# Relative position bias shifted on VectorE and GpSimd instead of through DRAM

### Which function is being tuned?

```python
def _band_bias(rel_bias):
    qi = jnp.arange(CHUNK, dtype=jnp.int32)[:, None]
    kn = jnp.arange(WINDOW, dtype=jnp.int32)[None, :]
    rel = kn - (WINDOW_CHUNKS - 1) * CHUNK - qi
    b = rel_bias.astype(jnp.float32)[_t5_bucket(rel)]
    return jnp.transpose(b, (2, 0, 1)).reshape(N_KV_HEADS, GQA_GROUP, CHUNK, WINDOW)
...
bias = _band_bias(rel_bias)
for l in range(DEPTH):
    h = _rmsnorm(x, norm_mix[l])
    z = h @ w_in[l]                       # q | k | v | pool channels
    a = window_sink_attention(q, k, v, attn_sink[l], bias)   # softmax(q k / 8 + bias), with a sink
    m = multiscale_pool(p, pool_w[l], pool_scale[l])
    x = x + jnp.concatenate([a, m], axis=-1) @ w_o[l]
    h = _rmsnorm(x, norm_ffn[l])
    x = x + (jax.nn.silu(h @ w_gate[l]) * (h @ w_up[l])) @ w_down[l]
return _rmsnorm(x, norm_final)
```

### Which lines change?

The store to DRAM and the eight shifted loads are gone. VectorE shifts each partition's row in place by its own distance (63 - query), in six steps of 32, 16, 8, 4, 2 and 1: partition p takes a step if the bit of its distance is set, which a mask column in `tabs` says. GpSimd then makes the tile `bias` from the shifted rows, adding NEG for keys before the sequence. The rest is unchanged.

```diff
--- before.py
+++ after.py
@@ -33,8 +33,8 @@
 REL = CH + WIN - 1
 BAND = 112
 
-STEP = 8
-BIAS_ROWS = CH // STEP + STEP - 1
+
+SHIFTS = (32, 16, 8, 4, 2, 1)
 BANK = 512
 HALF = BANK // 2
 
@@ -75,7 +75,8 @@
 C_ABSENT = C_FINAL + KT
 C_REL = C_ABSENT + 2
 C_ONEHOT = C_REL + NQ
-C_IDENT = C_ONEHOT + REL + 1
+C_SHIFT = C_ONEHOT + REL + 1
+C_IDENT = C_SHIFT + len(SHIFTS)
 N_TABS = C_IDENT + P
 
 
@@ -106,6 +107,12 @@
     return m
 
 
+def moved_rows():
+
+    distance = CH - 1 - np.arange(P) % CH
+    return np.stack([distance // shift % 2 for shift in SHIFTS], axis=1).astype(np.int32).view(np.float32)
+
+
 def absent_keys(core):
     return np.tile(np.array([[NEG if core - g <= 0 else 0 for g in range(2)]], np.float32), (P, 1))
 
@@ -137,8 +144,6 @@
         pool_d = work[:, 0:BANK].rearrange("p (w t) -> p w t", w=NG)
         z_q = work[:, 2 * BANK:3 * BANK]
         bias_rows = work[:, 3 * BANK:3 * BANK + NT * REL].rearrange("p (j r) -> p j r", j=NT)
-        bias_by_key = work[:, 4 * BANK + HALF:5 * BANK + HALF].rearrange("p (j k) -> p j k", j=NT)
-        bias_dram = nc.dram_tensor("bias_scratch", (2 * BIAS_ROWS * NT * REL,), F32)
         score = work[:, 0:2 * BANK].rearrange("p (g j k) -> p g j k", g=2, j=NT)
         prob = work[:, 2 * BANK:4 * BANK].rearrange("p (g j k) -> p g j k", g=2, j=NT)
         probT = work[:, 4 * BANK:6 * BANK].rearrange("p (g n) -> p g n", g=2)
@@ -164,6 +169,7 @@
         absent = tabs[:, C_ABSENT:C_ABSENT + 2]
         rel_small = tabs[0:NB, C_REL:C_REL + NQ]
         onehot = tabs[0:NB, C_ONEHOT:C_ONEHOT + REL]
+        shifted_rows = tabs[:, C_SHIFT:C_SHIFT + len(SHIFTS)].bitcast(mybir.dt.uint32)
         ident = tabs[:, C_IDENT:C_IDENT + P]
         fold = sb("fold", [P, P])
         neg_sink = sb("neg_sink", [P, L * NT])
@@ -223,8 +229,7 @@
         neg_sink_ready = sem("neg_sink_ready")
         bias_gathered = sem("bias_gathered")
         bias_rows_ready = sem("bias_rows_ready")
-        bias_stored = sem("bias_stored")
-        bias_loaded = sem("bias_loaded")
+        bias_moved = sem("bias_moved")
         bias_ready = sem("bias_ready")
         xT_squared = sem("xT_squared")
         tiles_added = sem("tiles_added")
@@ -404,19 +409,6 @@
             a.wait_ge(bias_gathered, 1)
             a.activation(bias_rows.rearrange("p (v j) r -> p v j r", v=2),
                          banks[:, 4:6, :].rearrange("p v (j r) -> p v j r", j=2)[:, :, :, 0:REL], ACT.Copy).then_inc(bias_rows_ready, 1)
-            a.wait_ge(bias_rows_ready, 1)
-            for h in range(2):
-                rows = bias_dram.ap().rearrange("(h q n) -> h q n", h=2, q=BIAS_ROWS)[h]
-                a.dma_start(rows, bias_rows[h * CH:h * CH + BIAS_ROWS, :, :].rearrange("p j r -> p (j r)")).then_inc(bias_stored, 16)
-            a.wait_ge(bias_stored, 32)
-            row = NT * REL
-            for h in range(2):
-                for j in range(NT):
-
-                    shifted = bass.AP(bias_dram, h * BIAS_ROWS * row + j * REL + CH - 1,
-                                      [[row - STEP, CH // STEP], [row - 1, STEP], [1, WIN]])
-                    a.dma_start(bias_by_key[h * CH:(h + 1) * CH, j, :], shifted).then_inc(bias_loaded, 16)
-
             a.wait_ge(squares_summed, 1)
             a.activation(rms[:, 0:1], b[6][:, 0:1], ACT.Sqrt, bias=eps[:, 0:1])
             a.activation(rms[:, EXT:EXT + 1], b[6][:, 1:2], ACT.Sqrt, bias=eps[:, 0:1]).then_inc(rms_ready, 1)
@@ -548,6 +540,13 @@
             g_.memset(pool_rows[CH:3 * P // 4, :], 0.0).then_inc(pool_cleared, 1)
             g_.wait_ge(pool_cleared, 1)
             g_.memset(pool_rows[3 * P // 4:BAND, :], 0.0).then_inc(pool_cleared, 1)
+            g_.wait_ge(pool_cleared, 2)
+            g_.wait_ge(tabs_loaded, 16)
+            g_.wait_ge(bias_moved, len(SHIFTS))
+            for g in range(2):
+                g_.tensor_copy(bias[:, g, :, 0:CH], bias_rows[:, :, CH:WIN]).then_inc(bias_ready, 1)
+                g_.tensor_tensor(bias[:, g, :, CH:], bias_rows[:, :, 0:CH],
+                                 absent[:, g:g + 1].unsqueeze(2).to_broadcast([P, NT, CH]), ALU.add).then_inc(bias_ready, 1)
             for n in range(GU0, NP):
                 g_.wait_ge(hi_ready, split_count(n))
                 g_.tensor_tensor(w_lo[:, place(n), LO_DVE:], piece(n)[:, LO_DVE:],
@@ -632,10 +631,15 @@
             v.wait_ge(rms_ready, 1)
             v.reciprocal(rstd[:, EXT:EXT + 1], rms[:, EXT:EXT + 1])
             v.reciprocal(rstd[:, 0:1], rms[:, 0:1]).then_inc(rstd_ready, 1)
-            v.wait_ge(bias_loaded, 2 * NT * 16)
-            for g in range(2):
-                v.tensor_copy(bias[:, g, :, 0:CH], bias_by_key[:, :, CH:]).then_inc(bias_ready, 1)
-                v.tensor_scalar(bias[:, g, :, CH:], bias_by_key[:, :, 0:CH], absent[:, g:g + 1], None, ALU.add).then_inc(bias_ready, 1)
+
+            v.wait_ge(bias_rows_ready, 1)
+            width = REL
+            for i, shift in enumerate(SHIFTS):
+                width -= shift
+                if i:
+                    v.wait_ge(bias_moved, i)
+                v.copy_predicated(bias_rows[:, :, 0:width], shifted_rows[:, i:i + 1].unsqueeze(2).to_broadcast([P, NT, width]),
+                                  bias_rows[:, :, shift:shift + width]).then_inc(bias_moved, 1)
 
             v.wait_ge(piece_done, P2)
             v.wait_ge(rstd_ready, 1)
@@ -1110,7 +1114,7 @@
         pools = pool_matrices(core).reshape(P, -1)
         own_inputs = {
             "xT": transposed(np.concatenate([own, previous, older])),
-            "tabs": np.ascontiguousarray(np.concatenate([cols, absent_keys(core), on_all_rows(buckets), np.eye(P, dtype=np.float32)], axis=1)),
+            "tabs": np.ascontiguousarray(np.concatenate([cols, absent_keys(core), on_all_rows(buckets), moved_rows(), np.eye(P, dtype=np.float32)], axis=1)),
             "pool_own": np.ascontiguousarray(pools[0:CH]),
             "pool_older": np.ascontiguousarray(pools[BAND:]),
         }
```

### Where does the old version spend its time?

How to read it: one execution, slowest core, us unless ns; L and a number is a source line. 1 busy time by engine, 2 the same in 40 slices (tenths; PEclk the granted TensorE clock), 3 DMA queues, 4 the chain that set the end, 5 groups by cost and what they waited for, 6 DMA issues and landing times.

```text
span 309.6 us, 3426 instructions; the slowest of 8 cores (304.1 to 309.6 us)
## 1 busy us (share of the span) xinstructions
PE 247.2 (80%) x1342; PEld 163.2 (53%) x1342; DVE 126.7 (41%) x154; ACT 112.8 (36%) x165; POOL 96.5 (31%) x41
## 2 busy tenths in 40 slices
PE   0899000889979999999989999998799987675674
PEld 0535000455438888888867774652466645443432
DVE  0500002127295999999959983031211110100001
ACT  1201000246668877787759701035311110120002
POOL 1000000001383999999959990000000000000000
PEclk9999755699999999999999999999999999999979
DMA  7999999910029999999999999999999999999991
GB/s 182 312 312 345 336 340 346 331 62 0 1 90 309 319 343 330 313 335 344 350 339 346 347 345 305 349 343 315 328 335 344 348 337 351 337 322 339 278 355 38
DMA packets 14315, 90.59 MB, mean 293 GB/s; under 512 B 1646, under 2 KB 2286, under 8 KB 4060
## 3 DMA queue, kind: packets, MB, share of 16 engines
q1 hardware_dynamic: 13440, 89.69, 86.5%
q10 hardware_dynamic: 860, 0.68, 0.9%
HBM read 90.01 MB, written 0.35 MB: 292 GB/s over the span
## 4 chain that ended last, share of the span: by engine, by line
PE 38%; DMA 34%; DVE 20%; ACT 3%; ACTq 2%; issue 1%
DVE w_lo L560 14%; DMA late<-in_w_gu 11%; DMA raw<-in_w_dn 10%; PE banks L818 9%; DMA work<-bias_scratch 9%; PE banks L783 5%; PE banks L791 5%; PE banks L774 3%; PE banks L762 3%; PE banks L840 2%; DMA bias_scratch<-work 2%; DMA tabs<-in_tabs 2%; PE banks L809 2%; PE banks L850 2%; ACT w_hi L382 2%; DVE work L689 1%
## 5 line engine op out<-in xcount | busy, mean ns | idle before, releaser
L553 POOL TENSOR_TENSOR w_lo<-raw,w_hi 128x640 fp32r<-128x640 f32 x33 | 95.1, 2918 | 89.0 <-ACT w_hi L382 89.0
L560 DVE TENSOR_TENSOR w_lo<-raw,w_hi 128x1408 fp32r<-128x1408 f32 x33 | 77.2, 2372 | 11.7 <-ACT w_hi L382 11.6
L382 ACT ACTIVATE w_hi<-raw 128x2048 fp32r<-128x2048 f32 x33 | 62.5, 1914 | 7.1 <-PE banks L791 5.0
L783 PE MATMUL banks<-late,x_own 128*64 128x256 f32 x208 | 24.2, 382 | 4.0 <-DMA late<-in_w_gu 3.2
L791 PE MATMUL banks<-w_hi,x_hi 128*128 128x512 f32 x88 | 24.6, 401 | 0.9 <-ACT x_hi L458 0.9
L791 PE MATMUL banks<-w_hi,x_lo 128*128 128x512 f32 x88 | 23.6, 390 | 0.0
L791 PE MATMUL banks<-w_lo,x_hi 128*128 128x512 f32 x88 | 23.6, 390 | 0.0
L783 PE MATMUL banks<-raw,x_own 128*64 128x256 f32 x176 | 20.8, 383 | 2.5 <-DMA raw<-in_w_gu 2.5
L762 PE MATMUL banks<-late,xg 128*128 128x512 f32 (+1 forms) x48 | 21.7, 604 | 0.3 <-DMA late<-in_w_in 0.3
L783 PEld LDWEIGHTS banks<-late,x_own 128*64 128x64 f32 x208 | 14.9, 137 | 11.4 <-issue 2.8
L875 PE MATMUL banks<-tabs,z 128*128 128x128 f32 x2 | 0.7, 434 | 24.8 <-DVE z L644 24.8
(11 more groups left out here) (174 smaller groups left out, 288.3 us busy)
## 6 DMA issues: line engine op xcount, KB each, us to landing
raw<-in_w_gu SPq DMA_DIRECT2D x31, 1024.0 KB, 32.3
late<-in_w_gu SPq DMA_DIRECT2D x13, 1024.0 KB, 31.4
raw<-in_w_dn SPq DMA_DIRECT2D x11, 1024.0 KB, 15.1
late<-in_w_dn SPq DMA_DIRECT2D x7, 1024.0 KB, 33.2
late<-in_w_in SPq DMA_DIRECT2D x5, 1024.0 KB, 16.0
raw<-in_w_o SPq DMA_DIRECT2D x5, 1024.0 KB, 12.9
raw<-in_w_in SPq DMA_DIRECT2D x5, 1024.0 KB, 11.8
late<-in_w_o SPq DMA_DIRECT2D x3, 1024.0 KB, 26.2
```

The source lines that it names most:

```text
L382: a.activation(w_hi[:, place(n), :], piece(n), ACT.Copy).then_inc(hi_ready, 1)
L553: g_.tensor_tensor(w_lo[:, place(n), LO_DVE:], piece(n)[:, LO_DVE:], w_hi[:, place(n), LO_DVE:].bitcast(F32), ALU.subtract).then_inc(lo_po ...
L560: v.tensor_tensor(w_lo[:, place(n), 0:LO_DVE], piece(n)[:, 0:LO_DVE], w_hi[:, place(n), 0:LO_DVE].bitcast(F32), ALU.subtract).then_inc(lo_ ...
L783: mm = pe.matmul(into[h * CH:(h + 1) * CH, 0:HALF], x_own[:, k0 + k, 0:CH], piece(n)[:, k * BANK + h * HALF:k * BANK + (h + 1) * HALF], st ...
```

### What were the times without the change?

| | |
|---|---|
| time, median of 3 runs | 313.69 us (312.16 to 313.95) |
| profiled execution, its own time | 311.55 us |
| its span, slowest core (core 0) | 309.6 us |
| spans of the 8 cores | 304.1 to 309.6 us, mean granted clock 0.947 to 0.957 |
| busy share of the span | TensorE 80%, VectorE 41%, ScalarE 36%, GpSimd 31% |
| DMA | 90.59 MB, weight queue 86.5% of the 16 engines' span |
| chain that ended last | TensorE 38%, DMA 34%, VectorE 20%, ScalarE 3% |
| of it, DMA work<-bias_scratch and bias_scratch<-work | 9% and 2% |
| GpSimd subtraction, 128x640, mean | 2918 ns |
| DMA GB/s in slices 8 to 12 of 40 (7.74 us each) | 331, 62, 0, 1, 90 |

### What happened to the run time?

Change in run time: -8.6%.

The changed kernel takes 288.4 us in the median of 4 runs (285.75 to 292.63), the kernel before 312.93 us (312.06 to 313.95). The ratio is 0.9142, with a 95% interval of 0.9095 to 0.9188: 8.6% less time, or 26.8 us of the 312.93. The ratio leaves out disturbed runs, in which the cores of one die had a lower clock (two of the four); that is why it gives about 286 us and not the median.

A forecast was written before the change was run, and what follows sets the result against it. The prediction took the bias round trip over DRAM to hold the first layer; savings of 24.8 us (gap) and 2 us (clock) were capped by the weight stream: 313.7 - 25.5 = 288 us, range 284 to 293.

The forecast's parts named there:

- The gap: First layer: TensorE idles 24.82 us after its third weight piece, awaiting scaled z from VectorE; removing this saves 24.8 us.
- ScalarE's issues held the square roots back: First layer: sums of squares ready at 19.3 us, roots run at 25.32; without the issues, reciprocals done near 20.
- The predicated copies: VectorE, first layer: six copies, 3,299 elements, about 4.2 us, or 8 if slow, ending before 30.3 us.
- GpSimd's tile: GpSimd, first layer: four operations of 256 elements take about 5 us and are needed only some 10 us later.
- The clock: TensorE, 5.9 us stretch behind the gap: clock 0.66; without the gap it should take 3.9, 2 us less.
- The cap by the weight stream: Weight stream, buffers full near 63 us: becomes the limit, so only its hole of about 25 us can be closed.
- The rest shifts as a whole: Remainder of the kernel: a stream at 97 to 94% of the DMA engines, shifts as a whole.

### Why was the prediction right, and the step of it that was not?

The forecast was 288 us (284 to 293) against 313.7 us; measured were 288.4 us, ratio 0.9142.

The main cause, shown by runs: TensorE's gap of 24.82 us was the wait of VectorE for a round trip over DRAM (the eight loads landed 27.78 us after the last issue), which stood in VectorE's program ahead of the scaling of z. The work in between needed no bias. With only the order changed, and all transfers kept, the gap closed, and the time fell to 295.34 us beside 310.45 us. With the in-place shifts, and the transfers put back beside them without a reader, the kernel took 288.81 us, and on the one core where the late square roots opened no gap the time from the start of TensorE's second weight piece to the split feed-forward was 45.91 us, beside 45.90 without the transfers: it was the wait, not the traffic. The Trainium skill, in "DMA: Bandwidth & Descriptors", section "Rules for kernel authors", gives the same advice: issue the DMA early, compute, and wait on its semaphore late. Here the order alone brought 17.5 of the 26.85 us by which that length became shorter.

Below, the stage is that same length, up to the first product of the split feed-forward, and the rest is what follows it.

- **The gap, 24.8 us.** Right. TensorE had idled from 30.3 to 55.1 us; in the changed kernel it goes on at 31.12 us with no gap behind its third weight piece.
- **ScalarE's issues held the square roots back.** Right, and needed: the roots ran at 25.3 us before and at 20.2 after. With the transfers put back on ScalarE beside the shifts they ran at 26.2, and the same six copies opened a gap of 1.48 us.
- **The predicated copies, about 4.2 us, hidden.** They took 4.91 us for 3,300 elements per partition (the prediction's 3,299 is one short). The term was 0.7 us too small, at no cost: z was ready 3.8 us before TensorE wanted it, and with the copies done three times (14.78 us) only 6.09 us showed as a gap.
- **GpSimd's tile, about 5 us, wanted 10 us later.** It took 1.95 us (25.88 to 27.83) and was wanted at 43.3. The size was wrong by more than double: it was scaled from two-input subtractions, most of which ran beside VectorE's, while two of the four operations are copies, at 0.40 us each, and the other two took 0.61 us each. Nothing hangs on it. With the tile made by VectorE instead, TensorE reached the feed-forward after the same 45.90 us.
- **The clock, 2 us.** Right. The eight matmuls and two transposes behind the gap took 5.38 and 0.66 us before, at a granted clock of 0.66, and 3.60 and 0.44 us after, at 1.00; over the eight cores this term is 1.5 to 2.8 us. The Trainium skill's "TensorE: Matmul & The Clock Gate", Part 1, names the two levels, 1.2 GHz when idle and 2.4 GHz when busy; the rows agree, with 5.38 against 3.60 us where part of the eight still ran at the lower one.
- **The cap by the weight stream, 25.5 us instead of the sum of 26.8.** The prediction said that without the gap the stream becomes the limit, because only its own hole of about 25 us, from full buffers at 63 us to 88.4, could be closed. This step failed in its mechanism. The stage became 26.85 us shorter (72.75 to 45.90), the uncapped sum, and on each of the eight cores it became shorter by that core's own gap and slower clock, to within 0.05 us. The rest did not grow by the 1.3 us that the cap would have cost, as far as its scatter lets one say: 217.6 and 217.5 us on the slowest cores, 215.6 and 216.2 in the mean of the eight, and 215.1 with the tile made by VectorE. The prediction took the hole as ending when TensorE frees a buffer, at 88.4 us. But data flow again only 2.6 us later, at 91 us, so the hole was about 27 us long and could not cap a sum of 26.8; in the changed kernel, where the buffers were full some 1.5 us sooner, about 3 us of it are left on the slowest core (33 GB/s from 62 to 64 us, data again from 65), and the stream was still waiting for TensorE there. That the forecast for the time was hit all the same is partly luck: the capped sum gave 288, which is the median of 288.4, while the ratio gives a gain of 26.8 us (interval 25.4 to 28.3) and 286 us. The time alone could not tell 25.5 from 26.8.
- **The rest shifts as a whole.** Right, to about 1 us: 217.6 us before, 217.5 with the change, 217.6 with only the order changed and 218.0 with the copies tripled, while the stage differs by up to 27 us. The single cores of these traces lie between 213.6 and 218.0 us.

The stretches of the kernel before in which the stream stops and starts (core 0; the last two columns are DMA share and GB/s):

```profile
62.00:64.00 2.00, 2.00 (x11) 1.28 (x10) 0.69 (x1) 0.00 (x0) 0.00 (x0) 1.00 0.49 201
64.00:66.00 2.00, 2.00 (x6) 0.82 (x5) 0.00 (x0) 0.00 (x0) 0.00 (x0) 1.00 0.07 29
...
88.40:91.00 2.60, 1.27 (x9) 0.83 (x8) 2.45 (x4) 0.00 (x0) 2.60 (x2) 1.00 0.01 3
91.00:92.00 1.00, 0.06 (x2) 0.07 (x1) 0.90 (x3) 0.81 (x2) 1.00 (x1) 1.00 0.87 319
```

Not tried: why eight loads of 32 KB take 27.78 us to land beside a weight stream that holds the DMA engines at 99%. Whether they would be fast with an idle stream stays open.

### What carries over to other kernels?

Read a wait at the place where it stands in its engine's program, and ask which of the instructions behind it need it: here a load that was wanted at 43 us held up work that was ready at 26. A long gap on TensorE costs its length plus the slower clock behind it (24.8 + 2.0 us here, 6.1 + 1.5 us with the copies tripled), while the gap of 1.48 us cost its length alone. And before capping a gain by another resource, see who waits for whom at the point of contact: a stream whose buffers are full is waiting, and it moves forward with its consumer, plus its own restart time.

### What was not expected of the hardware?

GpSimd's two-input work shows two speeds. Its additions for the bias took 609 ns for 256 elements, 2.4 ns each, while its subtractions of 640 elements took 2917 ns, 4.6 ns each, most of them while VectorE subtracts from SBUF too; the shortest, 1531 ns, comes to 2.4 ns again. By form on GpSimd in the changed kernel (busy us, mean ns), then the subtractions' least, median and greatest up to 75 us:

```profile
L552 POOL TENSOR_TENSOR w_lo<-raw,w_hi 128x640 fp32r<-128x640 f32 x33 | 95.2, 2917 | 37.3 <-ACT w_hi L387 37.3
L548 POOL TENSOR_TENSOR bias<-work,tabs 128x256 f32<-128x256 f32 x2 | 1.2, 609 | 0.0
...
L552 POOL TENSOR_TENSOR w_lo<-raw,w_hi x6: 1531/2982/3016, 50.3 to 74.6; 128x640 fp32r<-128x640 f32 x6
```

Where the two engines start together, GpSimd's time is close to the sum of the two and not its own slowed by half: here VectorE was done after 1.63 us and then idle, and GpSimd took 2.98, near 1.63 + 1.53.

```profile
50.26 1.63 DVE L559 TENSOR_TENSOR w_lo<-raw,w_hi 128x1408 fp32r<-128x1408 f32 x1 [0.70 <-ACT w_hi L387]
...
50.30 2.98 POOL L552 TENSOR_TENSOR w_lo<-raw,w_hi 128x640 fp32r<-128x640 f32 x1 [22.47 <-ACT w_hi L387]
```

The Trainium skill says in "GPSIMD Engine Reference", section "Key points", that GpSimd shares its SBUF interfaces with VectorE and contends with instructions of two SBUF inputs; the numbers agree with it, though no run here took VectorE's part away.

The lower clock came once without a long gap. In the changed kernel with the transfers put back beside the shifts, TensorE had idled 1.33 and 0.94 us ahead of the feed-forward, exactly as without them, and yet was granted 0.69 and then 0.50 of its clock for about 4 us. Five of its eight cores (1, 2, 3, 6 and 7) show it, and none of the 40 cores in the traces of the other five kernels. On core 1 the thirteenth product started 4.41 us after the first, and in the changed kernel 2.84. Stretches of that core:

```profile
66.00:68.00 2.00, 1.26 (x8) 0.84 (x8) 1.85 (x3) 0.57 (x1) 2.00 (x2) 1.00 0.66 131
68.00:70.00 2.00, 1.79 (x5) 1.46 (x6) 1.90 (x3) 1.97 (x5) 0.26 (x1) 0.69 1.02 365
70.00:72.00 2.00, 2.00 (x6) 1.62 (x5) 1.02 (x2) 0.03 (x1) 0.00 (x0) 0.50 0.92 320
72.00:74.00 2.00, 2.00 (x9) 1.57 (x9) 0.00 (x0) 1.18 (x1) 0.00 (x0) 0.96 0.95 320
```

What made the difference is open. Its 1.6 us cannot be found again at the end: from the feed-forward on, cores 1, 2 and 3 took 214.0 to 215.3 us, and cores 0, 4 and 5, which do not show it, 213.0 to 215.3.
